# Routing one tile behind, cached-key sums met later, spill weights cast by their gathers

## The chip, the cores and the metric

The kernel runs on the eight cores of one Trainium2 chip; each core does one prompt of 2048 tokens and four of the 32 sample tokens. The metric is device time in microseconds of the slowest core, as the median of several executions. Before: 1740.22 us, median of three (1732.8, 1740.22, 1794.05).

## The reference, cut to what matters

One decoder layer on a prompt and, with a paged cache, on single new tokens:

```python
proj = rmsnorm(x, g_mix) @ w_in            # q | k | v | B | C | h
att  = moba_attend(q, k, v)                # own block of 256 keys and the best 3 past blocks,
                                           # chosen by q . mean(keys of the block)
conv = B * short_conv(C * h)
h    = x + concat(att, conv) @ w_out
hn   = rmsnorm(h, g_ffn)
g    = argmax(hn @ w_rg + b_rg)            # one of 4 groups, then the 2 best of its 8 experts
ffn  = sum over the 2 experts e: gate_e * (silu(hn @ w_gate[e]) * (hn @ w_up[e])) @ w_down[e]
y    = rmsnorm(h + ffn, g_final)
```

For a sample token the means run over 8192 cached keys (32 blocks a head), and attention reads the three chosen blocks of 256 cached rows in each of 8 heads.

## The kernel before, in words

Five programs, one for an engine, each in the order written, meet by semaphores. SP (sync_program) issues most loads and stores, GpSimd (pool_program) the indirect DMAs. The stages:

1. **Projection** (17 tiles of 128 rows, in groups of four, each group followed by the convolution's products). Meanwhile GpSimd sums cached keys: add_keys(h, i) gathers 512 KB, and from the second piece of a head on adds it to accs[h % 3] (L529, L531). A head has 16 pieces, each waiting for the one before; even and odd heads are two chains, the odd one 8 pieces behind, 72 steps in all. The first piece of head h >= 3 waits for sum h - 3, as three accumulators serve all heads. VectorE's head_sum(h) (L767 to L769) waits for the 16 pieces and reduces them; SUM_TILE, SUM_CHOICE and SUM_IT (L102) say behind which projection tile, block choice or attention chunk it stands.
2. **Choice of blocks** for the prompt, 16 tiles, each with a small constant load.
3. **Attention**: 320 steps (STEPS) of score, exp and values; a chunk is four query tiles of one head, 32 chunks, with 4 to 16 steps each. After a chunk VectorE does reciprocal and product (L941, L943), three steps late. Three output banks let TensorE run up to two chunks ahead of VectorE. With chunk SI VectorE makes the samples' gates, then sample_blocks (L843 to L858) and sample_indices (L862), and GpSimd gathers rows for eight sample units (unit_rows, L553, two buffers). A unit is sample_unit on VectorE (L871 to L878), unit_exp on ScalarE, unit_values on TensorE; AT_IT and AT_TILE (L104, L105) place units 0 and 1 in attention and 2 to 7 behind tiles 0 to 5.
4. **Tiles**: after the casts of w_out (L952), for each of 17 tiles mix (output product), add_x, square and root, norm (L1015, L1017), bf16 copy and its store (L1300, L1302), transposes, their copy (L1306), router product, choose, rank, place, and scatter of token numbers on GpSimd (L564). Sixty stores of 256 KB of zeros (L477) run from SP beside the first tiles.
5. **Experts**: units alternate, an expert with up to 192 tokens and a spill unit of 128 rows for what is over 192, as long as there are 30 spill slots. TensorE's order is transposes(u + 1), gate_up(u), down(u - 1). Expert weights are loaded by SP to 3 buffers and cast by VectorE (L1121, L1137); spill weights are gathered by GpSimd to ovst (L603), and cast by VectorE (L1126, L1128, L1142). Rows of a gather whose index lies out of bounds are skipped. Per pair GpSimd issues nine or ten DMAs in a fixed order: token list, spill rows, two of the next expert's rows, gate, up, two of down, store of results.
6. **Combine**: two gathered result rows per token, final norm, store.

## Time and profile before

| | |
|---|---|
| the profiled execution | 1731.06 us |
| its span (core 5) | 1729.5 us |
| spans of the cores | 1692.3 to 1729.5 us |
| busy TensorE, VectorE, ScalarE, GpSimd | 954.0, 819.3, 610.9, 694.3 us |
| DMA | 316.60 MB, mean 183 GB/s |
| chain of waits | DMA 42%, issue 19%, TensorE 15%, VectorE 13% |

Engines are PE (TensorE), PEld (its weight load), DVE (VectorE), ACT (ScalarE), POOL (GpSimd) and SP. L12 is line 12 of the kernel before. In a timeline row the times are the start and the length in us, and the bracket is the idle time ahead of it with what ended it. The span is that of the slowest core from its first to its last instruction.

### The profile page before, as it was taken

The page shows a single profiled execution, that of the slowest core. Times are in us where ns is not written, and L with a number is a line of the kernel's source. Part 1 is how long each engine was busy: PE and PEld are TensorE (multiplying, and loading weights), DVE is VectorE, ACT ScalarE, POOL GpSimd, SP SyncE. Part 2 cuts the span into 40 slices and gives each one's busy share as a digit, 9 for nine tenths or more (in the row PEclk, how much of TensorE's full clock was granted, in tenths as well). Part 3 has the DMA queues.
Part 4 walks back from the last instruction along what each step waited for, and adds up shares of the span by engine and source line. Part 5 has one row for each costly group of instructions (what it writes and reads, how often), then busy time and mean ns, then how long its engine had stood idle before and what let it go on. Part 6 is the DMA issues. An engine that isn't in the chain of part 4 may idle for free.

```text
span 1729.5 us, 23466 instructions; the slowest of 8 cores (1692.3 to 1729.5 us)
## 1 busy us (share of the span) xinstructions
PE 954.0 (55%) x6681; PEld 600.4 (35%) x6681; DVE 819.3 (47%) x1545; ACT 610.9 (35%) x1046; POOL 694.3 (40%) x542
## 2 busy tenths in 40 slices
PE   0097858744946537435366651576676766667200
PEld 0043434333513213234243330454454544545100
DVE  1255645564744545333424445344454453545375
ACT  0055335213936424213233330334343343434222
POOL 1133333333343222113201113657777677674441
PEclk9999989865968666766667775778887878788555
DMA  6889899899988452792200004478878888778594
GB/s 191 232 196 223 185 198 198 157 163 183 186 159 170 76 152 92 227 315 63 65 13 19 19 19 128 152 244 258 273 257 254 275 252 276 251 253 287 178 317 167
DMA packets 127057, 316.60 MB, mean 183 GB/s; under 512 B 40010, under 2 KB 62310, under 8 KB 117716
## 3 DMA queue, kind: packets, MB, share of 16 engines
q0 software_dynamic: 57312, 109.24, 33.2%
q1 hardware_dynamic: 59780, 176.20, 29.6%
q10 hardware_dynamic: 9840, 29.65, 4.4%
q8 instruction: 59, 0.97, 0.2%
q14 instruction: 66, 0.54, 0.1%
HBM read 353.62 MB, written 80.30 MB: 251 GB/s over the span
## 4 chain that ended last, share of the span: by engine, by line
DMA 42%; issue 19%; PE 15%; DVE 13%; POOL 4%; ACT 4%; another core or an unknown queue 1%; DVEq 1%; ACTq 0%; SPq 0%; POOLq 0%
DMA arena<-ck,arena 21%; PE ps L1367 14%; DMA gbc<-ck,arena 10%; DMA yp<-arena 3%; DMA arena<-w_up,arena 2%; DMA arena<-w_gate,arena 2%; ACT arena L1300 1%; DVE arena L1142 1%; DVE arena L1128 1%; DVE arena L1126 1%; ACT arena L1306 1%; DVE arena L1017 1%; POOL arena L595 1%; DMA arena<-w_up 1%
## 5 line engine op out<-in xcount | busy, mean ns | idle before, releaser
L1367 PE MATMUL ps<-arena 128*128 128x512 bf16 (+5 forms) x4544 | 785.8, 335 | 351.9 <-DVE arena L1128 81.8
L1367 PEld LDWEIGHTS ps<-arena 128*128 128x128 bf16 (+2 forms) x4544 | 436.6, 121 | 644.4 <-issue 513.1
L531 POOL DMA_INDIRECT arena<-ck,arena x90 | 143.3, 1592 | 295.6 <-DMA arena<-ck,arena 273.2
L1370 PE MATMUL ps<-identb,arena 128*128 128x128 bf16 (+3 forms) x1272 | 103.9, 233 | 182.8 <-DVE arena L679 92.6
L1337 ACT ACTIVATE arena<-ps 64x512 f32<-64x512 f32 (+1 forms) x188 | 104.3, 595 | 235.8 <-DMA yrows<-arena 149.1
L1283 ACT ACTIVATE arena<-ps 128x512 bf16<-128x512 f32 (+1 forms) x320 | 145.2, 577 | 84.5 <-PE ps L1367 75.2
L1370 PEld LDWEIGHTS ps<-identb,arena 128*128 128x128 bf16 (+3 forms) x1272 | 83.0, 112 | 217.2 <-issue 203.3
L941 DVE RECIPROCAL arena<-ps 64x512 f32<-64x512 f32 x32 | 107.3, 3354 | 34.1 <-PE ps L1367 33.2
L564 POOL DMA_INDIRECT itab<-arena x34 | 33.7, 990 | 199.8 <-DVE arena L1009 168.6
L1126 DVE CAST arena<-arena 128x2048 bf16<-128x2048 f32 x30 | 38.0, 1266 | 157.7 <-DMA arena<-w_gate,arena 114.4
L1326 ACT ACTIVATE arena<-ps 128x1024 bf16<-128x1024 bf16 (+1 forms) x94 | 79.4, 886 | 70.7 <-issue 40.1
L595 POOL DMA_INDIRECT arena<-hrows,arena x64 | 84.5, 1321 | 18.5 <-issue 18.5
L603 POOL DMA_INDIRECT arena<-w_down,arena x60 | 66.3, 1105 | 60.8 <-DVE arena L1142 47.8
L553 POOL DMA_INDIRECT arena<-ck,arena x24 | 22.9, 953 | 151.5 <-PE ps L1367 124.2
L1121 DVE CAST arena<-arena 128x2048 bf16<-128x2048 f32 x64 | 77.4, 1246 | 10.3 <-DMA arena<-w_up 4.9
L531 POOL DMA_INDIRECT gbc<-ck,arena x30 | 47.8, 1594 | 82.0 <-DMA gbc<-ck,arena 81.3
L1128 DVE CAST arena<-arena 128x2048 bf16<-128x2048 f32 x30 | 36.9, 1228 | 79.6 <-DMA arena<-w_up,arena 52.9
L603 POOL DMA_INDIRECT arena<-w_gate,arena x30 | 54.1, 1804 | 43.3 <-DVE arena L1128 31.5
L1300 ACT ACTIVATE arena<-arena 128x1024 bf16<-128x1024 f32 x17 | 35.3, 2076 | 95.6 <-DVE arena L1017 93.9
L1367 PE MATMUL ps<-wr,arena 128*128 128x40 f32 x272 | 40.9, 318 | 39.6 <-ACT arena L1306 36.3
L646 POOL DMA_INDIRECT arena<-yrows,arena x34 | 40.8, 1199 | 37.5 <-DVE arena L1170 31.0
L1367 PEld LDWEIGHTS ps<-wr,arena 128*128 128x128 f32 x272 | 39.2, 229 | 43.3 <-issue 43.3
(226 smaller groups left out, 1207.4 us busy)
## 6 DMA issues: line engine op xcount, KB each, us to landing
arena<-w_gate SPq DMA_DIRECT2D x32, 1024.0 KB
arena<-w_up SPq DMA_DIRECT2D x32, 1024.0 KB
arena<-w_down SPq DMA_DIRECT2D x32, 1024.0 KB
arena<-xp SPq DMA_DIRECT2D x32, 512.0 KB
yrows<-arena ACTq DMA_DIRECT2D x32, 512.0 KB
yrows<-arena SPq DMA_DIRECT2D x60, 256.0 KB
arena<-w_in SPq DMA_DIRECT2D x8, 1536.0 KB, 9.9
yrows<-arena ACTq DMA_DIRECT2D x32, 256.0 KB
```

What stands on the lines that cost most here:

```text
L531: e.indirect_dma_start(compute_op=ALU.add, **piece).then_inc(s_G[h % 2], 16)
L595: e.indirect_dma_start(out=xb2[n % 2][0:nr, ci, :], out_offset=None, in_=hrows[:, :], in_offset=bass.IndirectOffsetOnAxis(ap=gI[0:nr, ci, ...
L603: e.indirect_dma_start(out=dst, out_offset=None, in_=src, in_offset=bass.IndirectOffsetOnAxis(ap=ovI[:, row, j:j + 1], axis=0), bounds_che ...
L941: own.mark(e.reciprocal(out=rec[it % 2][v0:v0 + 64, :], in_=bo[r0:r0 + 64, :]))
L1121: e.tensor_copy(out=dst.rearrange("p c f -> p (c f)"), in_=wst3[q % NWS]).then_inc(s_wc, 1)
L1126: e.tensor_copy(out=Wg[2].rearrange("p c f -> p (c f)"), in_=ovst[0]).then_inc(s_oc, 1)
L1128: e.tensor_copy(out=Wu[2].rearrange("p c f -> p (c f)"), in_=ovst[1]).then_inc(s_oc, 1)
L1283: e.activation(out=Pb[si % 6][:, i * 128:512], in_=bank(SCB[si % 4])[:, i * 128:512], func=AF.Exp).then_inc(s_ex, 1)
L1326: e.activation(out=xT2[u % 2][:, :, off:off + nr], in_=pTm[q % 2][:, :, 0:nr], func=AF.Copy).then_inc(s_mTe, 1)
L1337: e.activation(out=ybuf[b][0:nr, half * 512:(half + 1) * 512], in_=bank(4 + q % 2)[0:nr, :], func=AF.Copy).then_inc(s_ye, 1)
L1367: return e.matmul(out, lhsT=lhsT, rhs=rhs, start=start, stop=stop)
L1370: return e.transpose(out=out, in_=in_, identity=ident)
```

## The change

The sums of cached keys stand later in VectorE's program (SUM_TILE, SUM_CHOICE, SUM_IT), the samples' gates stand with the last chunk, and their blocks and indices behind attention; all eight sample units run behind tiles 2 to 9. In the tile stage TensorE makes the output product of tile t + 2 between transposes and router product of tile t, VectorE chooses for tile t - 1 and places tile t - 2, and ScalarE copies the transposed tile first, then makes the bf16 copy and the next tile's squares. A semaphore s_lr says that the logits were read, so the bank is free before the choice is done. Spill weights are gathered straight to bf16 (f32 in HBM, bf16 at the destination), without ovst and its casts; the gather waits for the last spill unit's gate and up products, that of down for its down products. Expert weights have five buffers, expert results two for each of the two row chunks, and the fourth load of expert weights waits for the spill tables. Semaphores of five small transposes and of their copies are merged to two (s_smT, s_smE), not shown below, nor are declarations and the new indices of waits on stores.

```diff
-SI = 24
-SUM_TILE = {6: 0, 10: 1, 14: 2}; SUM_CHOICE = {4: 3}; SUM_IT = {1: 4, 9: 5, 18: 6, 24: 7}
-AT_IT = {29: 0, 31: 1}
-AT_TILE = {t: t + 2 for t in range(6)}
+SI = 31
+SUM_TILE = {8: 0, 13: 1}; SUM_CHOICE = {2: 2}; SUM_IT = {1: 3, 9: 4, 18: 5, 27: 6, 31: 7}
+AT_TILE = {t: t - 2 for t in range(2, 10)}
...
-        NWS = 3
-        wst3 = [AV(i * 8 * KiB, [128, 2048], F32) for i in range(NWS)]
+        NWS = 5
+        wst3 = [AV(o_ * KiB, [128, 2048], F32) for o_ in (0, 8, 16, 152, 160)]
...
-        ybuf = [AV((30 + 4 * i) * KiB, [128, 1024], F32) for i in range(3)]
+        ybuf = [[AV((o_ + 4 * k) * KiB, [128, 1024], F32) for k in range(2)] for o_ in (30, 168)]
+        ybufo = AV(38 * KiB, [128, 1024], F32)
...
-            for h in range(5):
+            e.wait_ge(s_cvd[0], 16 * 8); e.wait_ge(s_cvd[1], 16 * 8)
+            for ct in range(2, 4):
+                e.dma_start(out=convP[ct], in_=cdr[ct]).then_inc(s_cvl, 16)
+            for h in range(7):
                 load_residual(h)
             e.wait_ge(s_hs, 8)
             e.dma_start(out=gbc[:], in_=g_ffn.partition_broadcast(128)).then_inc(s_gf, 16)
-            e.wait_ge(s_cvd[0], 16 * 8); e.wait_ge(s_cvd[1], 16 * 8)
-            for ct in range(4):
+            for ct in range(2):
                 e.dma_start(out=convP[ct], in_=cdr[ct]).then_inc(s_cvl, 16)
-            for h in range(5, 8):
-                load_residual(h)
+            load_residual(7)
             e.wait_ge(s_xz, 2)
...
+                    elif q == 3:
+                        e.wait_ge(s_ovT, 3)
...
-                if u >= 4:
-                    scatter(u - 4)
-            for t in range(4, NT):
+                if u >= 2:
+                    scatter(u - 2)
+            for t in range(6, NT):
...
-            for i in range(3):
-                e.memset(ap=ovst[i], constant=0.0).then_inc(s_oz, 1)
+            for W in (Wg[2], Wu[2], Wd[2]):
+                e.memset(ap=W.rearrange("p a b -> p (a b)"), constant=0.0).then_inc(s_oz, 1)
...
-                    e.wait_ge(s_oc, 3 * j - 1)
-                fetch(ovst[0], wg_r, 1, j, last_gu, s_og)
-                fetch(ovst[1], wu_r, 1, j, last_gu, s_ou)
+                    e.wait_ge(s_up, UNITS.index((1, j - 1)) + 1)
+                fetch(Wg[2].rearrange("p c f -> p (c f)"), wg_r, 1, j, last_gu, s_og)
+                fetch(Wu[2].rearrange("p c f -> p (c f)"), wu_r, 1, j, last_gu, s_ou)
                 if j >= 1:
-                    e.wait_ge(s_oc, 3 * j)
+                    e.wait_ge(s_D, YCH[UNITS.index((1, j - 1))])
                 for k in range(2):
-                    fetch(ovst[2][:, k * 1024:(k + 1) * 1024], wd_r, 2 + k, j, last_d, s_od[k])
+                    fetch(Wd[2][:, k, :], wd_r, 2 + k, j, last_d, s_od[k])
...
-                        if it == SI + 1:
-                            sample_blocks()
-                        if it == SI + 2:
-                            sample_indices()
-                        if it in AT_IT:
-                            sample_unit(AT_IT[it])
...
+            sample_blocks()
...
+            sample_indices()
...
-                own.mark(e.tensor_tensor(out=lg, in0=bank(6)[:, 0:40], in1=rb[:], op=ALU.add))
-                own.wait()
+                e.tensor_tensor(out=lg, in0=bank(6)[:, 0:40], in1=rb[:], op=ALU.add).then_inc(s_lr, 1)
+                e.wait_ge(s_lr, t + 1)
...
-            for t in range(NT):
...
+            for t in range(NT + 1):
...
-                if t >= 1:
-                    place(t - 1)
-                if t == 7:
+                if t >= 2:
+                    place(t - 2)
+                if t == 11:
                     e.wait_ge(s_ue, 8)
                     e.tensor_tensor(out=EsumH, in0=Esum.unsqueeze(2).to_broadcast([128, 8, 8]), in1=cf[:, 64:72].unsqueeze(1).to_broadcast([128, 8, 8]), op=ALU.mult).then_inc(s_2v, 1)
-                if t == 9:
+                if t == 13:
                     sample_end()
-                choose(t)
+                if t >= 1:
+                    choose(t - 1)
                 if t in AT_TILE:
                     sample_unit(AT_TILE[t])
...
-            def cast_gu(u):
...
-                else:
...
-                    e.wait_ge(s_og, 16 * (n + 1))
-                    e.tensor_copy(out=Wg[2].rearrange("p c f -> p (c f)"), in_=ovst[0]).then_inc(s_oc, 1)
-                    e.wait_ge(s_ou, 16 * (n + 1))
-                    e.tensor_copy(out=Wu[2].rearrange("p c f -> p (c f)"), in_=ovst[1]).then_inc(s_oc, 1)
...
+            def cast_gu(n):
+                if n >= 2:
+                    e.wait_ge(s_up, UNITS.index((0, n - 2)) + 1)
+                for part, dst in ((0, Wg[n % 2]), (1, Wu[n % 2])):
+                    q = 3 * n + part
                     e.wait_ge(s_w[q % NWS], 16 * (q // NWS + 1))
-                    e.tensor_copy(out=Wd[n % 2].rearrange("p c f -> p (c f)"), in_=wst3[q % NWS]).then_inc(s_wc, 1)
-                else:
-                    if n >= 1:
-                        e.wait_ge(s_D, YCH[UNITS.index((1, n - 1))])
-                    e.wait_ge(s_od[0], 16 * (n + 1)); e.wait_ge(s_od[1], 16 * (n + 1))
-                    e.tensor_copy(out=Wd[2].rearrange("p c f -> p (c f)"), in_=ovst[2]).then_inc(s_oc, 1)
+                    e.tensor_copy(out=dst.rearrange("p c f -> p (c f)"), in_=wst3[q % NWS]).then_inc(s_wc, 1)
...
-                early = u + 1 < NU and kind == UNITS[u + 1][0]
-                if early:
-                    cast_d(u)
-                if u + 1 < NU:
-                    cast_gu(u + 1)
+                if kind == 0:
+                    cast_d(n)
+                if u + 1 < NU and UNITS[u + 1][0] == 0:
+                    cast_gu(UNITS[u + 1][1])
...
-                if not early:
-                    cast_d(u)
...
+            e.wait_ge(s_2p, 3)
+            e.activation(out=gateT.rearrange("p b j -> p (b j)"), in_=bank(7)[0:8, 0:128], func=AF.Copy).then_inc(s_2a, 1)
...
-                e.wait_ge(s_hn, t + 1)
-                if t >= 3:
-                    e.wait_ge(s_hst[t % 3], 16 * (t // 3))
-                e.activation(out=hnb3[t % 3].rearrange("p (c q) -> p c q", c=8), in_=hn2[i].rearrange("p (q c) -> p c q", c=8), func=AF.Copy).then_inc(s_hnb, 1)
-                e.wait_ge(s_hnb, t + 1)
-                e.dma_start(out=hrows[t * 128:(t + 1) * 128, :], in_=hnb3[t % 3]).then_inc(s_hst[t % 3], 16)
...
+            h_squares(0)
+            for t in range(NT):
+                if t - 1 in AT_TILE:
+                    unit_exp(AT_TILE[t - 1])
                 e.wait_ge(s_hTp, t + 1)
                 if t >= 2:
                     e.wait_ge(s_lg, t - 1)
-                e.activation(out=hnT2[i], in_=pT32, func=AF.Copy).then_inc(s_hT, 1)
+                e.activation(out=hnT2[t % 2], in_=pT32, func=AF.Copy).then_inc(s_hT, 1)
+                if t >= 3:
+                    e.wait_ge(s_hst[t % 3], 16 * (t // 3))
+                e.activation(out=hnb3[t % 3].rearrange("p (c q) -> p c q", c=8), in_=hn2[t % 2].rearrange("p (q c) -> p c q", c=8), func=AF.Copy).then_inc(s_hnb, 1)
+                e.wait_ge(s_hnb, t + 1)
+                e.dma_start(out=hrows[t * 128:(t + 1) * 128, :], in_=hnb3[t % 3]).then_inc(s_hst[t % 3], 16)
+                if t + 1 < NT:
+                    h_squares(t + 1)
             e.wait_ge(s_ge, 1)
             e.activation(out=gex, in_=gex, func=AF.Exp).then_inc(s_gx, 1)
             e.activation(out=gap, in_=gap, func=AF.Exp).then_inc(s_gx, 1)
...
+                    yb_ = ybufo if kind else ybuf[n % 2][ci]
+                    if kind:
+                        if n >= 1:
+                            e.wait_ge(s_oy, 16 * n)
+                    elif n >= 2:
+                        e.wait_ge(s_ys[ci][n % 2], 16 * (n // 2))
...
+            e.wait_ge(s_2v, 3)
+            tr(bank(7)[0:8, 0:128], gate2, identf[:]).then_inc(s_2p, 1)
+            e.wait_ge(s_2v, 4); e.wait_ge(s_2a, 3)
+            mm(bank(7)[:, 128:152], cf[0:8, 80:208], physf, True, True).then_inc(s_2p, 1)
...
             mix(0)
+            mix(1)
             for t in range(NT):
-                if t >= 2:
-                    e.wait_ge(s_rB, t - 1)
-                if t == 0:
-                    unit_values(1)
-                if t - 1 in AT_TILE:
-                    unit_values(AT_TILE[t - 1])
-                if t == 8:
-                    sample_weight_sums()
-                if t + 1 < NT:
-                    mix(t + 1)
-                i = t % 2
                 e.wait_ge(s_hn, t + 1)
                 if t >= 1:
                     e.wait_ge(s_hT, t)
                 for c in range(8):
-                    ins = tr(pT32[:, c, :], hn2[i][:, c * 128:(c + 1) * 128], identf[:])
+                    ins = tr(pT32[:, c, :], hn2[t % 2][:, c * 128:(c + 1) * 128], identf[:])
                 ins.then_inc(s_hTp, 1)
+                if t + 2 < NT:
+                    mix(t + 2)
                 e.wait_ge(s_hT, t + 1)
                 if t >= 1:
-                    e.wait_ge(s_M, t)
+                    e.wait_ge(s_lr, t)
                 else:
                     e.wait_ge(s_wr, 64)
                 for c in range(8):
-                    ins = mm(bank(6)[:, 0:40], hnT2[i][:, c, :], wr[:, c, :], c == 0, c == 7)
+                    ins = mm(bank(6)[:, 0:40], hnT2[t % 2][:, c, :], wr[:, c, :], c == 0, c == 7)
                 ins.then_inc(s_lg, 1)
+                if t >= 2:
+                    e.wait_ge(s_rB, t - 1)
+                if t - 1 in AT_TILE:
+                    unit_values(AT_TILE[t - 1])
+                if t == 12:
+                    sample_weight_sums()
                 if t >= 1:
                     rank(t - 1)
             rank(NT - 1)
...
-                    e.wait_ge(s_oc, 3 * n + 2)
+                    e.wait_ge(s_og, 16 * (n + 1)); e.wait_ge(s_ou, 16 * (n + 1))
...
-                    e.wait_ge(s_oc, 3 * n + 3)
+                    e.wait_ge(s_od[0], 16 * (n + 1)); e.wait_ge(s_od[1], 16 * (n + 1))
```

## Rows read from the trace of the kernel before

**Rows 1.** Cores: span and mean granted TensorE clock.

```profile
core 5: 1729.5 us, clock 0.759
```

**Rows 2.** Stages: stretch, length, busy us of each engine, TensorE clock, DMA share, GB/s.

```profile
650.00:697.00 47.00, 35.12 (x170) 18.26 (x170) 27.52 (x17) 25.92 (x57) 8.87 (x9) 0.72 0.26 80
...
904.00:1044.00 140.00, 91.26 (x429) 55.31 (x427) 61.92 (x240) 45.33 (x51) 19.38 (x20) 0.73 0.06 20
...
1100.00:1610.00 510.00, 340.03 (x3028) 250.82 (x3028) 243.13 (x244) 197.94 (x334) 336.88 (x259) 0.80 0.80 259
```

**Rows 3.** Sum of cached keys (L769): its waits in total, then attention's four.

```profile
  DMA arena<-ck,arena: 85.3, 5
...
  DMA gbc<-ck,arena: 34.8, 2
...
429.37 1.89 DVE L769 TENSOR_REDUCE cf<-arena 128x64 f32<-128x1024 f32 x1 [6.83 <-DMA arena<-ck,arena]
...
497.09 1.86 DVE L769 TENSOR_REDUCE cf<-gbc 128x64 f32<-128x1024 f32 x1 [26.01 <-DMA gbc<-ck,arena]
...
559.31 1.86 DVE L769 TENSOR_REDUCE cf<-arena 128x64 f32<-128x1024 f32 x1 [20.57 <-DMA arena<-ck,arena]
...
619.38 1.86 DVE L769 TENSOR_REDUCE cf<-arena 128x64 f32<-128x1024 f32 x1 [33.13 <-DMA arena<-ck,arena]
```

**Rows 4.** Timeline, attention and its end: start, us, engine, operation, wait before.

```profile
448.38 3.36 DVE L941 RECIPROCAL arena<-ps 64x512 f32<-64x512 f32 x1 [1.85 <-PE ps L1367]
...
466.94 3.35 DVE L941 RECIPROCAL arena<-ps 64x512 f32<-64x512 f32 x1 [1.65 <-PE ps L1367]
...
627.11 0.46 DVE L846 MAX8 arena<-arena 8x8 f32<-8x32 f32 x4
...
700.24 0.69 DVE L943 TENSOR_TENSOR arena<-ps,arena 64x512 bf16<-64x512 f32 x1
...
719.85 12.05 PE L1367 MATMUL ps<-arena 128*128 128x512 bf16 x80 [23.17 <-DVE arena L952]
```

**Rows 5.** Timeline, one tile without sample work.

```profile
955.02 1.28 DVE L1017 SCALAR_TENSOR_TENSOR arena<-arena,rstd,gbc 128x1024 f32<-128x1024 f32 x1
...
960.36 3.60 PE L1367 MATMUL ps<-wr,arena 128*128 128x40 f32 x16 [2.73 <-ACT arena L1306]
...
961.23 0.29 ACT L1296 ACTIVATE rt<-ssq,epsb 128x1 f32<-128x1 f32 x1
...
965.54 5.63 PE L1367 MATMUL ps<-arena 128*128 128x512 bf16 x16 [1.53 <-DVE arena L1009]
...
969.40 1.28 DVE L1017 SCALAR_TENSOR_TENSOR arena<-arena,rstd,gbc 128x1024 f32<-128x1024 f32 x1
```

**Rows 6.** Timeline, one tile with a sample unit.

```profile
784.92 1.28 DVE L1017 SCALAR_TENSOR_TENSOR arena<-arena,rstd,gbc 128x1024 f32<-128x1024 f32 x1
...
810.66 10.59 PE L1367 MATMUL ps<-arena 128*64 128x8 f32 x64 [12.58 <-ACT arena L1261]
...
812.76 1.28 DVE L1017 SCALAR_TENSOR_TENSOR arena<-arena,rstd,gbc 128x1024 f32<-128x1024 f32 x1
```

**Rows 7.** Timeline, a unit's gathers and what they release.

```profile
729.18 0.94 POOL L553 DMA_INDIRECT arena<-ck,arena  x1 [41.58 <-PE ps L1367]
...
742.88 1.76 DVE L871 TENSOR_TENSOR arena<-arena 128x1536 f32<-128x1536 f32 x1 [0.40 <-DMA arena<-ck,arena]
```

**Rows 8.** Spill weights (L603): first gathers grouped, then one pair in the timeline.

```profile
L603 POOL DMA_INDIRECT arena<-w_gate,arena x29: 1008/2015/2373, 1100.6 to 1570.9; - x29
...
1221.27 2.06 POOL L603 DMA_INDIRECT arena<-w_gate,arena  x1 [0.68 <-issue]
...
1223.61 1.62 POOL L603 DMA_INDIRECT arena<-w_up,arena  x1 [0.27 <-issue]
...
1235.11 1.23 DVE L1128 CAST arena<-arena 128x2048 bf16<-128x2048 f32 x1 [2.53 <-DMA arena<-w_up,arena]
...
1236.69 4.05 PE L1367 MATMUL ps<-arena 128*128 128x128 bf16 x36 [2.78 <-issue]
```

More of the change, by code:

```diff
@@ L303, in build_program @@
         Wd = [AV(o_ + 8 * KiB, [128, 2, 1024], BF16) for o_ in WS]
-        ovst = [AV((152 + 8 * i) * KiB, [128, 2048], F32) for i in range(3)]
         xb2 = [AV((176 + 4 * i) * KiB, [128, 2, 1024], BF16) for i in range(2)]
@@ L610, in spill_store @@
                 e.indirect_dma_start(out=yrows[:, :], out_offset=bass.IndirectOffsetOnAxis(ap=ovI[:, 4, j:j + 1], axis=0),
-                                     in_=ybuf[2], in_offset=None, bounds_check=last_y, oob_is_err=False).then_inc(s_oy, 16)
+                                     in_=ybufo, in_offset=None, bounds_check=last_y, oob_is_err=False).then_inc(s_oy, 16)
             for j in range(NOV):
@@ L1144, in vector_program, with cast_d @@
+            def cast_d(n):
+                if n >= 2:
+                    e.wait_ge(s_D, YCH[UNITS.index((0, n - 2))])
+                q = 3 * n + 2
+                e.wait_ge(s_w[q % NWS], 16 * (q // NWS + 1))
+                e.tensor_copy(out=Wd[n % 2].rearrange("p c f -> p (c f)"), in_=wst3[q % NWS]).then_inc(s_wc, 1)
             cast_gu(0)
@@ L1187, in scalar_program @@
             own = Own(e, s_ao)
-            e.wait_ge(s_cwT, 1)
-            e.activation(out=convw[:], in_=bank(0)[:, 0:20], func=AF.Copy).then_inc(s_convw, 1)
+            e.wait_ge(s_smT, 1)
+            e.activation(out=convw[:], in_=bank(0)[:, 0:20], func=AF.Copy).then_inc(s_smE, 1)
             e.wait_ge(s_eps, 1)
@@ L1238, in scalar_program @@
                 if g == 4:
-                    e.wait_ge(s_scT, 1)
-                    e.activation(out=prevT[:].rearrange("p a b c -> p (a b c)"), in_=bank(0)[:, 480:512], func=AF.Copy).then_inc(s_prev, 1)
+                    e.wait_ge(s_smT, 3)
+                    e.activation(out=prevT[:].rearrange("p a b c -> p (a b c)"), in_=bank(0)[:, 480:512], func=AF.Copy).then_inc(s_smE, 1)
                 for ct in range(4):
@@ L1249, in scalar_program @@
                 if g == 3:
-                    e.wait_ge(s_cpT, 1)
-                    e.activation(out=misc8[0:2, :], in_=bank(0)[0:2, :], func=AF.Copy).then_inc(s_cpo, 1)
-            e.wait_ge(s_csT, 1)
-            e.activation(out=misc8[:], in_=bank(0)[0:8, :], func=AF.Copy).then_inc(s_cpo, 1)
+                    e.wait_ge(s_smT, 2)
+                    e.activation(out=misc8[0:2, :], in_=bank(0)[0:2, :], func=AF.Copy).then_inc(s_smE, 1)
+            e.wait_ge(s_smT, 4)
+            e.activation(out=misc8[:], in_=bank(0)[0:8, :], func=AF.Copy).then_inc(s_smE, 1)
             for t in range(16):
@@ L1283, in scalar_program, with h_squares @@
                     e.activation(out=Pb[si % 6][:, i * 128:512], in_=bank(SCB[si % 4])[:, i * 128:512], func=AF.Exp).then_inc(s_ex, 1)
-            for t in range(NT):
-                i = t % 2
+            e.wait_ge(s_2p, 3)
+            e.activation(out=gateT.rearrange("p b j -> p (b j)"), in_=bank(7)[0:8, 0:128], func=AF.Copy).then_inc(s_2a, 1)
+            def h_squares(t):
                 col = NT + t
-                if t == 0:
-                    unit_exp(1)
-                if t - 1 in AT_TILE:
-                    unit_exp(AT_TILE[t - 1])
                 e.wait_ge(s_hacc, t + 1)
@@ L1372, in tensor_program @@
             e.wait_ge(s_const, 96)
[L1373 to L1374 removed]
+            tr(bank(0)[:, 0:20], cw20[:], identf[0:20, 0:20]).then_inc(s_smT, 1)
+            e.wait_ge(s_smE, 1)
             def x_transposed(t):
```

90 lines of the change are left out of this document (27 added, 63 removed).

## The prediction

> **What bounds the kernel.** I read the cores first: core 5 sets the time [rows 1]. Then the stages: granted clock, busy time, DMA share [rows 2]. Then, stage by stage, the wait that ends last.
>
> In projection, choice of blocks and attention it is VectorE waiting for sums of cached keys. GpSimd's 128 accumulating gathers of cached keys run in two chains, each piece behind the one before it. VectorE meets the eight sums at fixed places in its program and stood 85.3 + 34.8 = 120.1 us for them [rows 3]: 86.5 us in attention (6.83 + 26.01 + 20.57 + 33.13, the four rows shown), so 33.6 us in projection. The sums become ready about every 60 us and the last at 619.4. Attention without such a wait needs far less: four query chunks of one head (40 steps of score, exp and values) took 448.4 to 466.9, 18.6 us, so eight heads 149 us [rows 4].
>
> In the tile stage (output product, router, choice, slots) no engine is full: TensorE 91 of 140 us, VectorE 62, ScalarE 45 [rows 2]. Each tile goes round all of them in turn: 14.4 us a tile without sample work, 27.8 with it [rows 5, 6].
>
> In the expert stage DMA is 80% busy and GpSimd 337 of 510 us [rows 2]. One pair of units (an expert, a spill tile) takes (1570.9 - 1100.6)/28 = 16.8 us [rows 8].
>
> **The sum goes against the profiled execution,** 1731.1 us (span 1729.5); the median of the three runs shown is 9 us above it.
>
> **1. Sums met later, samples behind attention.** Projection meets sums 0 and 1 at tiles 8 and 13, sum 2 goes to block choice, and all three are ready by then: 33.6 us of standing go, and attention starts at 427 - 34 = 393. GpSimd's chain is what it was; a head's first gather must now wait for a sum met later (head 3 for sum 0, head 6 for sum 3), but each has some 60 us of slack, since that sum was ready one head earlier. So the chain's end stays at 619, which I take with 10 us either way for other neighbours on the DMA engines. Attention meets the last sum in its chunk 31 of 0 to 31. Chunk 9 comes at 393 + 44 = 437 (sum 4: 429, no wait), chunk 18 at 479 (sum 5: waits to 497), chunk 27 at 540 (sum 6: waits to 559), chunk 31 at 580, or near 595 at the pace of the last chunks now (650 to 697 holds the last five, 56 steps of 320, 0.84 us a step, clock 0.72 [rows 2]; from 561 on some 40 steps), and waits for sum 7 to 619.4. TensorE and ScalarE have then finished all of attention. VectorE still owes 1.9 us of sum, 1.5 of sample gates and two chunk ends of 4.2: 631.2, where it is 700.9 now [rows 3, 4]. The chain, not attention, sets this end.
>
> Choosing the samples' blocks leaves its cover: it lies between attention and the casts of w_out, 6.2 us from 627.1 on [rows 4]. The stretch after it (memset, casts, two w_out loads one behind the other) is 18.8 us as now, so the first output product starts at 631.2 + 6.2 + 18.8 = 656.2, not at 719.8: **-63 us**. The order in SP's queue changes: residual rows of heads 5 and 6 go ahead of the wait for the last sum; two conv planes lie where keys are summed and load after it, under those 25 us. GpSimd's first unit gathers move to about 656, beside 15 MB of zero rows, and have 30 us until they are read. The merged semaphores for small transposes cost nothing: same instructions, same order.
>
> **2. The tile stage.** TensorE now runs the output product two tiles ahead, between transposes and router product; ScalarE takes the transposed copy before the bf16 one and the next square behind both; VectorE chooses one tile behind. What still goes round once a tile is: norm, transposes, copy, bf16 copy, square, root, norm. Now the norm starts at 955.02 and the root ends at 961.52, 6.5 us [rows 5]; the transposed copy no longer hides behind the 2.1 us bf16 copy, which adds that: 8.6. Work per tile is 6.2 VectorE (61.9/10), 4.5 ScalarE, 9.1 TensorE [rows 2]. TensorE's 9.1 holds products partly at 1.2 GHz; with its gaps I take 9.3 us. Bounds: 8.6, and 12.7 if TensorE stays at the slow rows: output product 5.63, router 3.60 [rows 5], transposes 2, rank 0.4, gaps 1.
>
> A sampled tile adds 5.1 us of values products (10.6 less the output product [rows 6]), 4 of VectorE, 3.2 of ScalarE with two table loads: 14.4 on TensorE. But unit u + 2 gathers only once the values of unit u are done, and that goes round in two tiles: gathers 13.7 us to the first product [rows 7], VectorE 4.2, norm and transposes 2.6, output product 5.3, router 2.0, values 5.1: 32.9, so 16.5 a tile. Low bound 14.4; high bound 19, with slower landings.
>
> From the first product: 10.2 to the first norm, 2 x 9.3, 8 x 16.5, 14.4 for tile 10 (last values), 5 x 9.3, 1.9 for the samples' end: 223.6; then 14 from the last norm to the last slots. 238 us against 719.8 to 1051.1 = 331: **-93 us** (bounds: 7.5 x 8.6 + 8 x 14.4 gives -117; 7.5 x 12.7 + 8 x 19 gives -47). The zero rows take SP until about 714, and GpSimd reaches the first scatter at about 722: covered, just.
>
> **3. Experts.** VectorE loses 90 casts of 1.2 us; twice as many result buffers let ScalarE pass its stores; five weight buffers prefetch further. None of these is the wait that ends last. That is the spill weights: TensorE starts a spill unit when the up gather has landed. Today: gate issued 1221.27, up 1223.61, up's cast 1235.11, product 1236.69 [rows 8]. The gathers go out once the staging is cast, about when the last spill product starts. Without staging they must wait until it has ended, 3.5 to 4.4 us later. Saved against this: cast and wait behind the landing, 1.6, and about 2 of GpSimd's issue, as a gather's issue goes from 2.0 towards its minimum of 1.0 [rows 8]. Sum: -0.2, so 16.6 a pair: **-6 us**. The issue and landing of a casting gather is shown nowhere: low end 1.0 us as the shortest row, giving 15.2 a pair (-48); high end two gathers on each other's heels, rival D. I take the middle because landing (11.5 us from issue [rows 8]) outweighs issue.
>
> Here a row and a rule meet. The row says the same gather issues in 1.0 to 2.4 us [rows 8]. The Trainium skill (SBUF — State Buffer, the passage on the "DVE blocks DMA" trap) says that GpSimd cannot write descriptors while VectorE runs a copy in a two-port mode. By that rule all nine issues of a pair near their minima, about 3 us in all, and the pair would be near 15.6.
>
> A rule against the change: the landing is slow when weights stream. The Trainium skill (DMA: Bandwidth & Descriptors, Queues, rings and completion order) has each DMA engine go round its queues packet by packet; five weight buffers keep SP's queue filled, so small gathers wait longer. That is rival B.
>
> The final combine is untouched. Sum: 1731 - 63 - 93 - 6 = 1569; the median of several runs lies a little above such an execution, so I say **1575 us**.
>
> **Rivals.**
> A (15%): experts come out at 15.2 us a pair: 30 x 1.4 = 42 less, 1533. For it: GpSimd's waits on casts vanish.
> B (20%): the spill rows become late. GpSimd now waits for the last spill unit's down product ahead of two down gathers, a store, token list and row gather; rows are asked for 5.1 us behind that product instead of about 1. With 7 us to land and 5.7 of TensorE work behind it the pair is 17.8 to 19, say 18.7: +63, about 1638. Against it: the weights may be later still, and hide it.
> C (13%): the tile stage stays serial (low clock, late gathers): -47 in place of -93: 1621. For it: clock 0.73 with TensorE 65% busy [rows 2].
> D (4%), slower: the gathers that cast land one behind the other, gate and then up, 11.5 us each behind the wait for the previous spill product of 3.7: 26.7 a pair instead of 16.6, +303, 1878. Place: TensorE waiting ahead of the spill product. Parts 1 and 2 save 156 us, so it turns slower from 16.8 + 5.2 = 22.0 us a pair.
> E (3%): attention stays at the pace of its last chunks now, 0.84 us a step over 320 steps [rows 2]: 269 us from 393, and the last chunk end 5: 667 instead of 631, 1611. Against it: chunks 4 to 7 ran nearly twice as fast [rows 4].
>
> **Numbers.** My forecast 45% (own range 1545 to 1605). The range for 8 in 10 takes in A, C and most of B: 1515 to 1645. About 2% is what a measurement of this kernel can tell from no change. Faster by more: everything but D and a little of B with a long chain: 0.94; within: 0.02; slower: 0.04.
>
> **What would show it.** Step 1: no VectorE wait for keys in projection, the longest one ahead of chunk 31 ending near 619, first output product near 656. Step 2: norms 9 to 10 us apart without samples, 16 to 17 with. Step 3: gate gathers 16.6 us apart; TensorE's longest wait ahead of spill products, ended by a DMA. It is wrong if the chain ends elsewhere than 619, if norms stand over 12 apart, or if the pair exceeds 18.

## The result, and the profile after

The changed kernel takes 1685.59 us, the median of four runs (1683.5 to 1689.0); the kernel before took 1748.62, its median with a fourth execution. The ratio is 0.964, 95% interval 0.956 to 0.973: faster, by 3.6%. The forecast was 1575 with a range of 1515 to 1645, so the time lies 41 us above the range, and the gain is less than half of the one forecast. (In some executions of every kernel one half of the chip runs slow; they are left out of every ratio and range here, but not of the medians, so that a median can lie above the executions it is given with.)

The cores of the profiled execution after: span and granted TensorE clock of the slowest, to be held against [rows 1].

```profile
core 5: 1683.8 us, clock 0.759
```

So 1729.5 - 1683.8 = 45.7 us are to be accounted for. The timeline of core 5 after, at the borders of the stages (start, us, engine, line, operation, what the engine waited for; an L number is a line of the kernel that ran, here the changed one):

```profile
667.85 8.56 PE L1350 MATMUL ps<-arena 128*128 128x512 bf16 x32 [19.27 <-DVE arena L949]
...
904.58 0.23 DVE L1007 TENSOR_SCALAR arena<-arena,cf 128x2 int32<-128x2 f32 x1
...
922.67 2.77 POOL L580 MEMSET arena<- 128x2048 bf16 x1 [14.39 <-DVE arena L1110]
...
1580.29 5.41 POOL L641 MEMSET arena<- 128x1024 f32 x6 [10.17 <-DMA yrows<-arena]
```

They are the first output product, the last tile's slots, GpSimd's clearing ahead of the experts, and its clearing ahead of the combine. The same four stand at 719.85, 1050.91, 1069.00 and 1619.71 before.

| stretch | before | after | change | forecast |
|---|---|---|---|---|
| start to first output product | 719.9 | 667.9 | -52.0 | -63 |
| tile stage, to the last slots | 331.1 | 236.7 | -94.3 | -93 |
| last slots to GpSimd's clearing | 18.1 | 18.1 | 0 | 0 |
| expert stage | 550.7 | 657.6 | **+106.9** | **-6** |
| combine | 109.8 | 103.5 | -6.3 | 0 |
| sum | 1729.5 | 1683.8 | -45.7 | -162 |

The first two parts of the change gave 146 us of the 156 forecast. The third took back 107. (Why the combine became 6 us shorter was not followed up.) The windows after, in the columns of [rows 2] (stretch, length, busy us of TensorE, its weight loads, VectorE, ScalarE, GpSimd, then clock, DMA share, GB/s), show an expert stage in which everything became idler, DMA included: 66% and 211 GB/s, where it was 80% and 259 in [rows 2].

```profile
955.00:1567.00 612.00, 356.17 (x2989) 246.02 (x2990) 133.95 (x153) 192.72 (x329) 270.88 (x258) 0.73 0.66 211
```

A stage that slows down while every resource frees itself is waiting in a circle. The waits of that stage after (engine and line, what it waited for, us in total, times, longest) name the members, and the timeline shows one turn of it.

```profile
ACT arena L1320 <- DMA yrows<-arena: 286.5, 25, 13.4
POOL arena L605 <- PE ps L1350: 269.5, 31, 11.7
PE ps L1350 <- ACT arena L1320: 213.5, 41, 10.0
```

```profile
1404.86 1.49 POOL L605 DMA_INDIRECT arena<-w_down,arena  x1 [8.74 <-PE ps L1350]
...
1407.88 1.02 POOL L612 DMA_INDIRECT yrows<-arena  x1 [0.27 <-issue]
...
1410.47 1.00 POOL L621 DMA_INDIRECT arena<-hrows,arena  x1 [0.27 <-issue]
...
1413.88 1.09 ACT L1320 ACTIVATE arena<-ps 128x512 f32<-128x512 f32 x2 [11.33 <-DMA yrows<-arena]
...
1414.62 1.86 PE L1350 MATMUL ps<-arena 128*128 128x512 bf16 x4 [7.85 <-ACT arena L1320]
...
1417.29 1.89 PE L1350 MATMUL ps<-arena 128*64 128x512 bf16 x4 [0.80 <-issue]
...
1419.10 1.04 PE L1353 MATMUL ps<-identb,arena 128*128 128x128 bf16 x8
...
1419.93 4.60 PE L1350 MATMUL ps<-arena 128*128 128x192 bf16 x36
...
1425.29 1.50 POOL L605 DMA_INDIRECT arena<-w_down,arena  x1 [8.84 <-PE ps L1350]
```

Read it as a chain. At 1404.86 GpSimd is released by the end of a spill unit's down product and issues two down gathers; 3.0 us later, at 1407.88, comes the store of the spill result of two units before. ScalarE has to wait for that store before it may write the next spill result into the one buffer: it starts at 1413.88, 6.0 us behind the store's issue, after 11.3 us of standing. TensorE had stood 7.9 us, as its product banks were full, and goes on at 1414.62. It then has the expert's down product, transposes, the next expert's gate and up products and the spill down product to do, 10.7 us, and that releases GpSimd at 1425.29: 3.0 + 6.0 + 0.7 + 10.7 = 20.4 us. All of it hangs on the new wait for s_D. (The spill unit's token rows, asked for at 1410.47, go through the same wait; a second circle through them is found below.)

The same waits are in the kernel before, but they were loose. Its timeline in the same stretch:

```profile
1390.48 1.08 PE L1367 MATMUL ps<-arena 128*64 128x512 bf16 x4 [0.41 <-issue]
...
1391.50 0.62 PE L1370 MATMUL ps<-identb,arena 128*128 128x128 bf16 x8
...
1391.95 3.67 PE L1367 MATMUL ps<-arena 128*128 128x192 bf16 x36
...
1392.78 0.99 POOL L603 DMA_INDIRECT arena<-w_down,arena  x1 [0.27 <-ACT arena L1337]
...
1395.30 1.02 POOL L610 DMA_INDIRECT yrows<-arena  x1 [0.27 <-issue]
...
1397.89 1.00 POOL L619 DMA_INDIRECT arena<-hrows,arena  x1 [0.27 <-issue]
...
1403.03 1.09 ACT L1337 ACTIVATE arena<-ps 128x512 f32<-128x512 f32 x2 [8.47 <-DMA yrows<-arena]
...
1404.02 6.71 PE L1367 MATMUL ps<-arena 128*128 128x128 bf16 x40 [6.82 <-DVE arena L1128]
...
1407.77 0.42 DVE L1156 TENSOR_TENSOR arena<-ps,arena 128x256 bf16<-128x256 f32 x1 [0.26 <-PE ps L1367]
```

There GpSimd waited for the cast that empties the staging, which is done before the spill down product ends. Its down gathers go out at 1392.78, the store at 1395.30. ScalarE already stood 8.5 us for that store, to 1403.03 (in the whole stage 22 times, 136.0 us by its list of waits), but that is 1 us ahead of the end of TensorE's wait for the up weights, at 1404.02, and TensorE asks for the emptied bank only behind the 32 gate and up products that it starts then. Their last one ends at about 1407.7, where VectorE's product of the two results starts; the first copy out of the banks ended at about 1403.6. So in this pair the store had some 4 us to spare, no more.

A part of the circle is a slower TensorE. The last three groups of its 10.7 us are the same work in both timelines: the second part of the expert's down product, eight transposes, 36 products with 192 columns. Before they took 1.08 + 0.62 + 3.67 = 5.4 us, at a granted clock of 1.00 from 1390.4 to 1395.7; after, 1.89 + 1.04 + 4.60 = 7.5 us, at 0.69 from 1417.2 to 1424.6, behind the 7.9 us that TensorE had stood: 2.2 us more, in a place where they lengthen the circle. Over the whole expert stage TensorE's busy time rose less, from 352.4 to 371.0 us (0.6 a pair), as slow products stood elsewhere before: the 32 that start at 1404.02, behind 6.8 us of standing, took 3.7 us there and 2.0 after. The clock of the windows fell from 0.80 to 0.73; no run separates the clock from the standing, but it was back at 0.81 to 0.83 (from 952 to 1430) in the kernels below in which both circles are cut.

### The profile page after: what moved, and what is told of

Read it like the earlier page. It is cut to its first block, busy times and chain, and to the rows that moved or that the text cites. A ratio compares the mean times of both kernels' runs of the same rounds, so it can differ in the third digit from the quotient of the medians.

```text
span 1682.6 us, 23242 instructions; the slowest of 8 cores (1654.2 to 1683.8 us)
## 1 busy us (share of the span) xinstructions
PE 937.9 (56%) x6681; PEld 585.9 (35%) x6681; DVE 708.9 (42%) x1455; ACT 609.8 (36%) x1050; POOL 634.3 (38%) x542
## 4 chain that ended last, share of the span: by engine, by line
DMA 43%; issue 23%; PE 18%; DVE 7%; ACT 4%; POOL 2%; another core or an unknown queue 1%; ACTq 0%; DVEq 0%; SPq 0%; POOLq 0%
DMA arena<-ck,arena 26%; PE ps L1350 15%; DMA gbc<-ck,arena 7%; DMA yrows<-arena 5%; PE ps L1353 3%; DMA arena<-yrows,arena 2%; ACT arena L1320 2%; ACT arena L1306 1%; DVE arena L1148 1%; DMA arena<-w_out 1%; DMA arena<-w_up,arena 1%; DMA arena<-itab 1%; DVE arena L1016 1%; ACT arena L1282 1%; POOL arena L605 1%
## 5 line engine op out<-in xcount | busy, mean ns | idle before, releaser
L1350 PE MATMUL ps<-arena 128*128 128x512 bf16 (+5 forms) x4544 | 766.7, 326 | 360.9 <-ACT arena L1320 204.3
L1350 PEld LDWEIGHTS ps<-arena 128*128 128x128 bf16 (+2 forms) x4544 | 413.4, 113 | 650.6 <-issue 505.3
L1139 DVE TENSOR_TENSOR arena<-ps,arena 128x384 bf16<-128x384 f32 (+1 forms) x62 | 30.6, 493 | 503.1 <-PE ps L1350 208.6
L605 POOL DMA_INDIRECT arena<-w_down,arena x60 | 73.8, 1230 | 259.8 <-PE ps L1350 251.5
L1119 DVE CAST arena<-arena 128x2048 bf16<-128x2048 f32 x64 | 77.0, 1246 | 0.0
L1353 PE MATMUL ps<-identf,arena 128*128 128x128 f32 (+3 forms) x149 | 31.0, 376 | 75.3 <-DVE arena L840 39.1
L597 POOL DMA_INDIRECT arena<-hrows,arena x64 | 60.2, 941 | 19.3 <-issue 17.0
L1353 PEld LDWEIGHTS ps<-identf,arena 128*128 128x128 f32 (+3 forms) x149 | 24.5, 194 | 77.5 <-issue 77.4
L1343 ACT ACTIVATE arena<-arena 128x1024 f32<-128x1024 f32 x17 | 18.0, 1057 | 64.5 <-DVE arena L1151 64.5
L1126 DVE CAST arena<-arena 128x2048 bf16<-128x2048 f32 x32 | 40.6, 1270 | 0.0
L605 POOL DMA_INDIRECT arena<-w_gate,arena x30 | 31.6, 1055 | 20.7 <-PE ps L1350 10.3
```

The source lines that it names most:

```text
L597: e.indirect_dma_start(out=xb2[n % 2][0:nr, ci, :], out_offset=None, in_=hrows[:, :], in_offset=bass.IndirectOffsetOnAxis(ap=gI[0:nr, ci, ...
L605: e.indirect_dma_start(out=dst, out_offset=None, in_=src, in_offset=bass.IndirectOffsetOnAxis(ap=ovI[:, row, j:j + 1], axis=0), bounds_che ...
L1119: e.tensor_copy(out=dst.rearrange("p c f -> p (c f)"), in_=wst3[q % NWS]).then_inc(s_wc, 1)
L1126: e.tensor_copy(out=Wd[n % 2].rearrange("p c f -> p (c f)"), in_=wst3[q % NWS]).then_inc(s_wc, 1)
L1350: return e.matmul(out, lhsT=lhsT, rhs=rhs, start=start, stop=stop)
L1353: return e.transpose(out=out, in_=in_, identity=ident)
```

## The experiments

**The two halves of the change apart.** The changed kernel with the expert stage of before:

```diff
-        NWS = 5
+        NWS = 3
...
-                    e.wait_ge(s_D, YCH[UNITS.index((1, j - 1))])
+                    e.wait_ge(s_oc, 3 * j)
                 for k in range(2):
-                    fetch(Wd[2][:, k, :], wd_r, 2 + k, j, last_d, s_od[k])
+                    fetch(ovst[2][:, k * 1024:(k + 1) * 1024], wd_r, 2 + k, j, last_d, s_od[k])
```

> The changed kernel with the whole expert stage of the kernel before (staged spill weights cast by VectorE, three weight buffers, one result buffer for each chunk). If the first two parts of the change gave what the stage starts say (1069.0 to 922.7, 146 us) and the third alone lost, the pair is 16.8 us again and the time 1731 - 146 = 1585, 1575 to 1600. The rival, that an earlier start or its neighbours slow the expert stage whatever its code: pair 18 or more, over 1620.

Measured: 1582.3 us, ratio 0.907 (0.901 to 0.914); a second time on another chip 1586.2, 0.907 (0.901 to 0.912). And the kernel before with only the expert stage of the changed one, the same edit the other way round:

> The kernel before with only the expert stage of the changed one (and the merged semaphores for small transposes, without which too many would be in use). If the third part alone lost: pair 20.5 us, time 1731 + 107 - 6 = 1832, 1815 to 1850, 5 to 6% slower than before. The rival, that parts 1 and 2 and part 3 hurt each other: pair under 18.5 and time under 1780.

Measured: 1864.9 us (the profiled execution 1845.0), ratio 1.069 (1.058 to 1.080); gate gathers at 1400.70, 1421.25 and 1441.73, 20.5 us apart. So the two halves add up (0.907 times 1.069 is 0.970, measured 0.964), neither needs the other, and the third part alone makes a kernel that is 7% slower, a little more than expected. What remained was why.

**Move the store out of the circle.** In the changed kernel:

```diff
+                if j >= 2:
+                    spill_store(j - 2)
                 if j >= 1:
                     e.wait_ge(s_D, YCH[UNITS.index((1, j - 1))])
                 for k in range(2):
                     fetch(Wd[2][:, k, :], wd_r, 2 + k, j, last_d, s_od[k])
-                if j >= 2:
-                    spill_store(j - 2)
```

> The changed kernel with one edit: GpSimd issues spill_store(j - 2) ahead of the wait for the last spill unit's down product instead of behind the two down gathers. Theory 1 (a ring through the one spill result buffer: down product of spill j-1 ends, two down gathers 3.0 us, store issued 1.0 and landed 5 us later, ScalarE copies the next spill result 1.1, TensorE 10.4 us to the next spill down product, 20.4 in all): ScalarE's wait for yrows vanishes, TensorE no longer waits for ScalarE, the pair falls to 15.5 to 17.5 us and the time to 1535 to 1600. Theory 2 (gathers that cast land later, or the DMA engines give less): the store's place changes nothing, the pair stays at 20 to 21 us, 1670 to 1700, TensorE waits for w_up or w_down. Theory 3 (the wait for the down product itself is the ring, by rows asked for late): at most 2 us of the pair go, 1625 to 1685, TensorE waits for hrows.

Measured: 1691.8 us, ratio 0.971 (0.965 to 0.976): nothing gained. A second spill result buffer instead of the move,

```diff
-        NWS = 5
+        NWS = 4
-        ybufo = AV(38 * KiB, [128, 1024], F32)
+        ybufo = [AV(o_ * KiB, [128, 1024], F32) for o_ in (38, 160)]
...
-                        if n >= 1:
-                            e.wait_ge(s_oy, 16 * n)
+                        if n >= 2:
+                            e.wait_ge(s_oy, 16 * (n - 1))
```

> The changed kernel with the spill store in its place, but two spill result buffers in turn (the fifth weight buffer gives its space, so four weight buffers). Theory 1: the copy of a spill result waits for the store of two units before, which has landed; the pair falls as with the store moved, 15.5 to 17.5 us, 1535 to 1600. Theories 2 and 3: no change beyond 1 us a pair, 1655 to 1700.

gave 1705.2 us, 0.978 (0.972 to 0.985). By its time the first is as theory 2 expects, and the second lies 5 us above the range of theories 2 and 3: it looks as if the store were not the matter. But the profile of the first of them, with the store moved, shows that the wait did go and another stands in its place, the one that theory 3 names; its waits and one turn in its timeline:

```profile
PE ps L1353 <- DMA arena<-hrows,arena: 257.3, 27, 11.3
POOL arena L605 <- PE ps L1350: 213.4, 27, 10.5
```

```profile
1402.93 1.50 POOL L605 DMA_INDIRECT arena<-w_down,arena  x1 [8.93 <-PE ps L1350]
...
1407.86 1.00 POOL L621 DMA_INDIRECT arena<-hrows,arena  x1 [0.27 <-issue]
...
1416.33 1.01 PE L1353 MATMUL ps<-identb,arena 128*128 128x128 bf16 x8 [9.13 <-DMA arena<-hrows,arena]
...
1423.19 1.49 POOL L605 DMA_INDIRECT arena<-w_down,arena  x1 [8.07 <-PE ps L1350]
```

ScalarE's wait for yrows is no longer among the large ones. TensorE waits for rows of hrows instead, 257 us of a wait that the changed kernel does not have (291 us in the run with two spill result buffers). The circle: GpSimd is released at 1402.93, asks for the spill unit's token rows 4.9 us later (two down gathers, the token list), they are there 8.5 us behind that, and TensorE needs 6.9 us to the next spill down product: 20.3 us. This is rival B's circle. By coincidence it has the length of the store's, so while both stand, cutting one shows nothing. (The slower clock is in this one too: TensorE's 6.9 us ran at a granted clock of 0.70.)

**Move the rows instead.** The rows of spill unit j + 1 are asked for ahead of the wait, the store stays behind it:

```diff
+                if j + 1 < NOV:
+                    spill_rows(j + 1)
                 if j >= 1:
                     e.wait_ge(s_D, YCH[UNITS.index((1, j - 1))])
```

> The changed kernel with one edit: the token rows of spill unit j + 1 are gathered ahead of GpSimd's wait for the last spill down product, not behind it; the store stays. The run with the store moved showed a second ring of 20.3 us: down product ends, two down gathers 3.0, tokens 1.9, the row gather asked for and 8.5 to its landing, 6.9 of TensorE to the next down product. Theory 1 (two rings of the same length behind one wait, store and rows): the store's ring is whole, the pair stays at 20 to 21 us, 1665 to 1700, ScalarE waits for yrows and TensorE no longer for hrows. Theory 2 (the rows alone are the ring, the store only follows them): 16 to 18 us, 1550 to 1620.

Measured: 1696.7 us. Its waits between 1000 and 1450 are the store's again:

```profile
ACT arena L1325 <- DMA yrows<-arena: 251.3, 21, 12.9
...
PE ps L1355 <- ACT arena L1325: 201.8, 42, 9.8
```

**Move both.** The two edits together:

> The changed kernel with both moved ahead of the wait: spill store j - 2 and the rows of spill unit j + 1. Theory 1: both rings are cut, the pair falls to 15.5 to 17.5 us and the time to 1540 to 1610. Theory 2 (DMA itself gives less, or gathers that cast land late): the pair stays over 19, now with TensorE waiting for w_gate, w_up or w_down.

Measured: 1571.2 us (1562.8 to 1583.1); its gate gathers run from 940.6 to 1427.4 in 29 steps of 16.8 us. With neither moved 1685.6, with the store 1691.8, with the rows 1696.7, with both 1571.2: two circles of one length behind one wait. (These are from different chips; the kernel before took 1732 to 1757 on all of them.) The edits that were single fixes gained nothing, and 121 to 126 us come with the second one, whichever it is.

**Take the wait away instead of what stands behind it.** GpSimd's order is left as the change made it, but the spill down weights have two buffers (and the expert weights four instead of five), so that the wait is for the down product of two spill units before:

```diff
-                if j >= 1:
-                    e.wait_ge(s_D, YCH[UNITS.index((1, j - 1))])
+                if j >= 2:
+                    e.wait_ge(s_D, YCH[UNITS.index((1, j - 2))])
                 for k in range(2):
-                    fetch(Wd[2][:, k, :], wd_r, 2 + k, j, last_d, s_od[k])
+                    fetch(Wd[2 + j % 2][:, k, :], wd_r, 2 + k, j, last_d, s_od[k])
```

> The changed kernel with its own order in GpSimd's queue, but two buffers in turn for the spill down weights (and four weight buffers instead of five), so that GpSimd waits for the down product of two spill units before. Theory 1 (the wait for the last spill down product ahead of store and rows is the cause): the wait vanishes without any edit of store or rows, the pair falls to 15.5 to 17.5, 1540 to 1610. Theory 2 (casting gathers or DMA): 19 to 21 us, 1650 to 1700.

Measured: 1585.4 and 1588.0 us, two executions (the median of all five is 1629.9). The pair is 17.3 us, from 945.3 to 1446.9 in 29 steps. The gathers still cast, and move the same bytes to bf16, as in the changed kernel, and 98 us are gone: neither the cast in the DMA nor its landing is the cause.

**What else is in the third part.** The gate and up gathers ahead of token list and expert rows:

> As the run with store and rows both moved, and besides the gate and up gathers of a spill unit go ahead of its token list and of the expert's rows, so that behind the wait only two down gathers stand before the gate gather. If the gate and up gathers' landing is what ends last after both rings are cut, the pair is 0.5 to 2 us shorter than there; if not, the same within 0.3 us a pair, 10 us in all.

Measured: 1606.8 us, 36 longer than with store and rows moved, a pair of 18.0 us: neither outcome that was expected. The wait for the last spill unit's gate and up products, which stands ahead of these gathers, now stands ahead of the expert's rows, token list, store and spill rows too. Rows of hrows are what TensorE stands for most:

```profile
PE ps L1358 <- DMA arena<-hrows,arena: 108.6, 22, 6.5
```

ScalarE's standing for yrows also grew, from 132 to 232 us, and with it TensorE's for ScalarE came to 41 us. Which of the things behind that wait costs the 36 us was not tried.

With store and rows moved, but the buffers of before (three for weights, one for each expert result):

> Store and rows ahead of the wait, but with three weight buffers and one result buffer for each expert chunk as before the change. The prediction costed the added buffers at nothing. If that holds, the time is that of store and rows first with them, 1571, within 15 us. The rival: without the two rings the prefetch or ScalarE's wait for the expert's own store is what ends last, and the pair grows by 0.7 us or more, 1590 to 1630.

Measured: 1562.5 us, one execution (the median of all four is 1601.4), against 1551.6 to 1559.2 with the added buffers on the same chip. By that single execution the buffers are worth 3 to 11 us, inside the 15 expected. With a second spill result buffer besides:

> Store and rows ahead of the wait, and two spill result buffers in turn (four weight buffers instead of five). In the run without the second buffer ScalarE still stood 132 us for yrows between 1000 and 1450. If that standing holds TensorE's next down products, the pair falls by 0.5 to 1.5 us, 1525 to 1560; if DMA or the up gather ends last there (TensorE waited 60 us for w_up), the time stays within 12 us of 1571.

Measured: 1567.4 us, ratio 0.900 (0.894 to 0.906), not better than without it (next run): what was left of ScalarE's standing cost nothing that this run could show.

**What the third part is worth once both circles are cut,** on one chip with the kernel that has the old expert stage:

> The changed kernel with the expert stage of before, a second time, on one chip with the next one. Expected as the first time, 1575 to 1590.

> Store and rows ahead of the wait, a second time, beside the changed kernel with the old expert stage: what the third part of the change is worth once its two rings are cut. The prediction's term was 0.2 us a pair, 6 in all. Its own mechanism (no staging, no casts): 0 to 25 us shorter than the old expert stage. The rival, that it is worth nothing or loses: the same or longer.

Measured: old experts 1586.2, ratio 0.907 (0.901 to 0.912); store and rows ahead of the wait 1558.5, ratio 0.891 (0.886 to 0.897). The executions, 1573.0 to 1589.1 against 1551.6 to 1559.2, do not overlap. The kernel with both circles cut is the fastest of all, 7.5% below the changed one by the two ratios (0.891 / 0.964). The gate gathers of the two profiles (the first run with the old experts, its slowest core 1, and the second with both moved, its slowest core 5; operation, count, ns least/median/most, first and last start):

```profile
L603 POOL DMA_INDIRECT arena<-w_gate,arena x30: 1008/2034/2070, 940.1 to 1420.1; - x30
```

```profile
L605 POOL DMA_INDIRECT arena<-w_gate,arena x30: 1008/1013/1845, 943.5 to 1418.4; - x30
```

They give 16.55 and 16.38 us a pair: 5 us in 29 pairs, where the prediction had 6. The rest of the 19.1 us between the two spans is behind the last gather: 48.0 us to the clearing before the combine against 35.0, and a combine of 108.4 against 104.0 (the first gather is 3.4 us later, which goes against it). Which part of the edit shortens this end was not tried.

## Why the prediction was wrong

**Step 1, sums met later: right in kind, 11 us short.** The four sums after that correspond to [rows 3], and the chunk end behind the last:

```profile
444.48 1.91 DVE L771 TENSOR_REDUCE cf<-arena 128x64 f32<-128x1024 f32 x1
...
508.93 1.86 DVE L771 TENSOR_REDUCE cf<-gbc 128x64 f32<-128x1024 f32 x1 [24.57 <-DMA gbc<-ck,arena]
...
568.33 1.87 DVE L771 TENSOR_REDUCE cf<-arena 128x64 f32<-128x1024 f32 x1 [18.40 <-DMA arena<-ck,arena]
...
629.29 1.87 DVE L771 TENSOR_REDUCE cf<-arena 128x64 f32<-128x1024 f32 x1 [42.38 <-DMA arena<-ck,arena]
...
640.48 0.69 DVE L939 TENSOR_TENSOR arena<-ps,arena 64x512 bf16<-64x512 f32 x1
```

Projection has no such wait any more, attention has the three that were named, and the longest stands ahead of chunk 31. But it ends at 629.3, not at 619, the edge of the 10 us allowed; what stands behind it took 1.7 us longer than worked out (641.2 for 631.2, first output product 667.9 for 656.2). The chain was level with the old one until 382 us (its 77th gather at 382.07 for 382.83), 12 us behind at the 105th (505.71 for 493.92) and 10 at the last, the 128th (623.06 for 613.02). In the stretch where it fell behind, up to 520, SP loads ten residual tiles from 420 on, where it had loaded six from 447. That these transfers cost it the time was not tried.

**Step 2, the tile stage: right to 1 us, in part by luck,** as two errors inside it cancel. Its norms after:

```profile
677.57 1.28 DVE L1016 SCALAR_TENSOR_TENSOR arena<-arena,rstd,gbc 128x1024 f32<-128x1024 f32 x1
...
701.52 1.28 DVE L1016 SCALAR_TENSOR_TENSOR arena<-arena,rstd,gbc 128x1024 f32<-128x1024 f32 x1
...
843.41 1.28 DVE L1016 SCALAR_TENSOR_TENSOR arena<-arena,rstd,gbc 128x1024 f32<-128x1024 f32 x1
...
888.91 1.28 DVE L1016 SCALAR_TENSOR_TENSOR arena<-arena,rstd,gbc 128x1024 f32<-128x1024 f32 x1
```

First product to first norm 9.7 (said 10.2), two tiles 24.0 (18.6), eight sampled tiles and tile 10 141.9 (146.4), five tiles 45.5, so 9.1 each (46.5, 9.3 each), to the last slots 15.7 (15.9). (Redone with the ends of the central sum, the prediction's lower bound is -115, not -117; nothing hangs on it.) Rival C, a tile stage that stays serial, did not happen, nor did E: attention was held by the chain, as before.

**Step 3, the expert pair: this is the step that failed.** Its sentence "None of these is the wait that ends last. That is the spill weights" looked for the pace in the weights, and the sum saved 0.2 us a pair there. As a total that term was about right, as the kernel with both circles cut shows (16.4 us a pair, 16.6 said). What the step left out is that GpSimd's new wait stands ahead of things that others need. The measured pair is (1536.2 - 961.9)/28 = 20.5 us, and in the turn shown 2.2 us of the circle are products at the lower clock, a term that the step did not have.

**Rival B** named the place and the rows, at 20%, and was undersized. With the store moved, its terms measured 4.9 us to the request (5.1 said), 8.5 to land (7), and 6.9 of TensorE (5.7), the last at a granted clock of 0.70; the sum is 20.3 where it took 18.7, from a range of 17.8 to 19. It mentioned the store only as one more thing to be issued ahead of the rows. Who waits for the store (ScalarE, for the one spill result buffer), and who waits for ScalarE (TensorE, for its product banks), was not followed up; that circle, 20.4 us, is the one that set the pace. "Twice as many result buffers let ScalarE pass its stores" was true of the expert's stores alone: the spill result kept its single buffer. The kernel before already showed ScalarE standing for yrows 8.5 us in the pair shown above; that wait, with some 4 us to spare, had no place in the working.

**Rivals A and D.** The pair of 15.2 us (A) came in none of the runs: with both circles cut it is 16.1 to 16.8, with the second down buffer 17.3. D came neither in place nor in size: TensorE waited only 10.6 us in all for an up gather. The kernel before, given this expert stage alone, did turn slower, but by the store's circle: from 1000 to 1450 ScalarE stood 154.6 us for yrows there and TensorE 115.6 for ScalarE.

**The two rules.** The gate gather in the changed kernel's profile takes 1055 ns on average where it took 1804, the up gather 1000 where it took 1513; the down gathers, which TensorE now releases beside VectorE's casts, rose from 1105 to 1230. All GpSimd's DMAs of that stage together took 353 us before and 287 after, 2.2 us a pair: the 2 of the sum, not the 3 of the rule. The kernel with both circles cut shows a down gather beside a cast and one without:

```profile
1199.15 2.35 DVE L1124 CAST arena<-arena 128x2048 bf16<-128x2048 f32 x2
1199.71 1.91 POOL L605 DMA_INDIRECT arena<-w_down,arena  x1 [3.65 <-PE ps L1355]
...
1201.89 0.99 POOL L605 DMA_INDIRECT arena<-w_down,arena  x1 [0.27 <-issue]
```

The gather that starts within the two casts takes 1.91 us, to 0.1 us behind their end, and the next, beside no cast, 0.99. This agrees with the Trainium skill (SBUF — State Buffer, the passage on the "DVE blocks DMA" trap), that GpSimd cannot write descriptors while VectorE copies in a two-port mode. The pair of 15.6 us that was worked out from it was not reached: the issue times did not end last.

The other rule is that each DMA engine goes round its queues packet by packet (the Trainium skill, DMA: Bandwidth & Descriptors, Queues, rings and completion order). The prediction worked out from it that fuller queues delay small gathers, and tied this to rival B. B's circle came from the place of the row gather in GpSimd's order instead, and the one execution with three weight buffers was no faster than those with five, so no run here shows that the added prefetch cost anything.

## What to carry to other kernels

When a wait is added to an in-order queue, list everything issued behind it, who waits for each, and follow every such line until it comes back to what the wait needs; the longest circle is the new pace, and a buffer that is single closes one easily. When a stage stands more, look at TensorE's granted clock too: here the standing came with slower products, which made the circle longer. If a fix of the circle that the profile names gains nothing, look at the profile of the fixed kernel before the theory is dropped: two circles of one length hide each other, and only both fixes together show. Ask of each instruction behind the wait whether it needs the event at all; here neither store nor rows did, and placing them ahead of it turned a 3.6% gain into 11%.

## What the runs showed of the hardware

Gathers that cast from float32 to bfloat16 are issued as fast as those that don't: up gathers 1.00 us each in the changed kernel, as the shortest row before. A 128-row store by index held its buffer for 6.0 us from its issue of 1.02, and a 128-row gather of tokens took 8.5 us until TensorE could start, for an issue of 1.00. That is why a position in GpSimd's queue mattered more than GpSimd's load (630 us of 1683.8 after). The same 36 products of TensorE took 3.67 us in a stretch with a granted clock of 1.00 and 4.60 in one with 0.69.
